# A hybrid decoder layer on eight cores: the residual as an input of its own, and the heads' attention products copied by ScalarE

## The chip, the cores and the metric

The kernel runs on the 8 cores of one Trainium2 chip. Every core runs the same program on its own share of the tokens, and nothing is passed between cores. The time is that of the slowest core, in microseconds of device time; a run is one execution of all eight.

A core has five engines with a queue of instructions each: TensorE (PE, matrix products), VectorE (DVE), ScalarE (ACT), GpSimd (POOL) and SyncE (SP, here only an issuer of transfers). Each queue is worked off in the order in which it was written; the queues meet at semaphores only. Transfers that SP, ACT or POOL issue run on the core's 16 DMA engines.

## The reference

One layer of a hybrid decoder, for a prompt of 512 tokens and 8 single tokens of other sequences. What matters here, cut down:

```python
u = _rmsnorm(hp, g_mix[i])
q, k, v, z, xbc, dt = _split_proj(u, w_in[i])
o_attn = _attn_out(_prompt_diff_attn(q, k, v, lam), w_subln[i], lam_init)
...
y, st = _ssd_chunked(xs, dtv, a, bm, cm)
o_ssm = _ssm_out(y, xs, d_skip[i], z, w_ssm_norm[i])
mix = jnp.concatenate([o_attn, o_ssm.astype(o_attn.dtype)], axis=-1)
...
h = h + mix @ w_out
u = _rmsnorm(h, g_ffn)
h = h + jnp.square(jax.nn.relu(u @ w_up)) @ w_down
e = _rmsnorm(p_l @ w_ple, w_ple_norm) * jax.nn.sigmoid(h @ w_ple_gate)
return h + e
```

The `h` of `h = h + mix @ w_out` is the layer's input itself. On a core it is needed for the core's own 64 prompt tokens, its one single token and one empty column: 66 columns, called `ht`, the residual.

## The kernel before

**Weights.** All weights are cut into units of 1 MB (128 partitions x 2048 numbers), 205 of them, in the order in which they are used. SP loads each unit into a buffer `raw`. ACT makes a first half `wh` of it (a copy in a shorter format, line 538), DVE the second half `wl` (the difference, line 848), and PE multiplies with both: lines 1385 and 1433 for products over all 516 columns of the input, 1445 and 1449 for products over the core's own columns. When PE has done a unit, its buffer is free, and SP may load the next unit into it (the wait in line 513). In the second part the ring has 11 `raw` buffers.

**Steps.** The program is a list of steps, one or a half unit each, and each engine's code walks over the same list with a function `side(s)` for the extra work of step `s`. In the first part the units are X, Q, Z, C, B, then K and V (8 units each, two steps a unit: products with the first half, then with the second). `S_V` is V's first step. In the second part, from step `S_TWO`, come two small units (PLE), then OUT (16, the product with `w_out`), UP (64), DN (64) and GT (16).

**Attention, beside the V units.** For head h PE makes the scores (line 1679, from the keys `kt`), DVE and ACT the softmax, PE turns the weights (line 1669, into the first 256 columns of PSUM bank 6) and ACT copies them as `wt` (line 711). PE turns the V rows (line 1658) and ACT copies them as `vtok` (line 718). PE makes the head's product (line 1648, 64 columns further right in bank 6), and a copy brings it into `ot`, called `xo` in the profile (line 1150). PE does not turn the next weights but one, nor make the next product, before the product copied earlier has left the bank. In the same steps ACT and POOL multiply the 16 cache pages of V (lines 728 and 1343), which POOL fetches by gathers, and DVE sums them (line 1126).

**The residual.** `ht` lies over the place of the keys `kt`, so it can be loaded only when all scores are made and the keys are stored. Line 740 loads it on ACT's queue in step `S_TWO + 1` out of the 516 columns of the input `x`, in 16 x 128 pieces of 264 bytes. DVE adds the first output product to it in line 1209. One buffer of the weights' ring, `K_SLOT`, lies over the keys too; the fifth unit of the second part goes there, and the function `wait_dead` makes SP wait for the last scores (line 453), the new token's product and the stored keys before it loads it.

Of the kernel before, what the change touches and what calls it, by code (L numbers as in the profile page):

```python
# [37 lines left out]
ACT = mybir.ActivationFunctionType  # L38
# [5 lines left out]
KT = D_MODEL // P  # L44
OWN = SEQ // NCORES
PREV = SEQ - OWN
TU = SEQ + 4
TH = TU // 2
N = OWN + 2
# [3 lines left out]
NH, DK, AW = 8, 64, 1024  # L53
# [49 lines left out]
S_C, S_K, S_V, S_TWO = (AT[(k, 0)] for k in ("C", "K", "V", "PLE"))  # L103
# [16 lines left out]
K_SLOT = 14  # L120
# [9 lines left out]
def ring(first, later):  # L130

    return [first[w % len(first)] if w < W_TWO else later[(w - W_TWO) % len(later)] for w in range(len(UNITS))]


SLOT, HSLOT = ring(RAW_FIRST, RAW_LATER), ring(HI_FIRST, HI_LATER)
# [60 lines left out]
def build(nc, d, d_out):  # L196
    with ExitStack() as ctx:
# [8 lines left out]
        def at(name, shape, where, dt=F32):  # L206
            return nc.alloc_sbuf_tensor_at(name, [P] + shape, dt, offset=where)[:]
# [39 lines left out]
        ht = at("ht", [KT, N], r_x + 2 * CHUNK)  # L247
# [94 lines left out]
        ps = ctx.enter_context(nc.psum_tensor("ps", [P, 8, 512], F32))  # L342

        def sem(name):
            return ctx.enter_context(nc.semaphore(name))

        def sems(name, n):
# [52 lines left out]
        q_bl, a_mm, a_sc, a_nm, a_ex, a_r, b_mm, b_cp, v_turned, v_rows, c_mm, o_cp, v_own = (sem(n) for n in (  # L400
            "q_blocks", "scores", "scores_read", "neg_max", "exp_done", "row_factors", "weights_turned",
            "weights_copied", "v_turned", "v_rows", "attn_product", "attn_copied", "v_own"))
# [6 lines left out]
        h_in, h_res, h3_f = sem("own_x_landed"), sem("h_ready"), sem("h3_ready")  # L409
# [4 lines left out]
        k_out_done, v_out_done = sem("k_stored"), sem("v_stored")  # L414
# [25 lines left out]
        def halves(w):  # L440

            return [slice(0, UNIT)] if 1 < w < len(UNITS) - 1 else [slice(0, UNIT // 2), slice(UNIT // 2, UNIT)]
# [5 lines left out]
        def wait_dead(eng, slot):  # L448

            if slot in DEAD_AT:  # L450
                eng.wait_ge(tiles_dead, DEAD_AT[slot])
            if slot == K_SLOT:
                eng.wait_ge(a_mm, NH)
                eng.wait_ge(sn_prod, 1)
                eng.wait_ge(k_out_done, 16)

        def wait_read(eng, f):

            eng.wait_ge(psum_read[f % 2], f // 2 + 1)
# [27 lines left out]
        AV_AT = {min(S_V + 2 * h + 4, S_TWO + 1): h for h in range(NH)}  # L487
# [12 lines left out]
        @block.sync  # L500
        def _(sp):
            sp.dma_start(gmix, d["g_mix"]).then_inc(g_in, 16)
            for c, tiles in enumerate(X_CHUNKS):
                tiles = slice(tiles.start, tiles.stop)
                sp.dma_start(xt[:, tiles], d["x"][:, tiles]).then_inc(x_in[c], 16)
                if c in (0, 2):
                    for w in range(2):
                        part_ = halves(w)[c // 2]
                        sp.dma_start(raw[SLOT[w]][:, part_], d["w"][w][:, part_])\
                            .then_inc(start_landed[w] if c else landed[SLOT[w]], 16)  # L510
            for w in range(2, len(UNITS)):
                if BEFORE[w] is not None:
                    sp.wait_ge(unit_done, BEFORE[w] + 1)
                elif w >= W_TWO:
                    wait_dead(sp, SLOT[w])
                for i, part_ in enumerate(halves(w)):
                    sp.dma_start(raw[SLOT[w]][:, part_], d["w"][w][:, part_])\
                        .then_inc(end_landed if i else landed[SLOT[w]], 16)
            sp.wait_ge(f_y2, 1)
            sp.dma_start(d_out["y"][:, Y_DVE:], et[:, Y_DVE:]).then_inc(out_done, 16)  # L520
# [3 lines left out]
        def _(act):  # L524
            A = act.activation
# [67 lines left out]
            def side(s):  # L593
# [10 lines left out]
                if s in OWN_END:  # L604
                    g = OWN_END[s]
                    kd, _, us = OWN_GROUPS[g]
                    rows, width = (NC_ - 3, 256) if kd == "C" else (OWN + 1, 512)
                    act.wait_ge(unit_done, W[us[-1]] + 1)
                    if g >= 2:
                        act.wait_ge(own_turned, g - 1)  # L610
                    A(tok[g % 2][0:rows, 0:width], ps[0:rows, 6, 0:width], ACT.Copy).then_inc(own_cp, 1)
# [79 lines left out]
                h, odd = divmod(s - (S_V - 1) + 2, 2)  # L691
# [9 lines left out]
                h, odd = divmod(s - (S_V - 1), 2)  # L701
# [4 lines left out]
                h, odd = divmod(s - (S_V + 1), 2)  # L706
# [5 lines left out]
                if kind == "Vlo":  # L712
                    wait_read(act, FULL[("V", t)])
                    A(vo[:, t], xr[t % 2][:, 3 + PREV:3 + PREV + N], ACT.Copy).then_inc(v_own, 1)
                h, odd = divmod(s - (S_V + 2), 2)
                if 0 <= h < NH and not odd:
                    act.wait_ge(v_turned, h + 1)
# [16 lines left out]
                if s == S_TWO:  # L734
                    act.wait_ge(v_own, NH)
                    act.dma_start(d_out["v"], vo).then_inc(v_out_done, 16)
                if s == S_TWO + 1:
                    act.wait_ge(k_out_done, 16)
                    act.wait_ge(c_mm, NH)
                    act.dma_start(ht, d["x"][:, :, PREV:PREV + N]).then_inc(h_in, 16)  # L740
                if s == S_TWO + 2:

                    act.wait_ge(o_cp, NH)
# [18 lines left out]
            for s in range(STEPS + 3):  # L762
                if s <= S_TAIL and s not in (S_TWO - 1, S_TWO):
                    hi_upto(AHEAD[s] + {1: 3, 3: 1}.get(s, 0))
                if s <= S_TAIL:
                    side(s)
# [72 lines left out]
        def _(dve):  # L839
# [71 lines left out]
            def side(s):  # L911
# [231 lines left out]
                    tt(mix[:, tiles, 1], ot[:, tiles], mix[:, tiles, 0].bitcast(F32), ALU.subtract).then_inc(mixa_lo, 1)  # L1143


                if s in AV_AT:
                    h = AV_AT[s]
                    dve.wait_ge(c_mm, h + 1)
                    o0 = 4 * OWN
                    dve.tensor_copy(ot[:, h, 0:OWN], ps[:, 6, o0:o0 + OWN]).then_inc(o_cp, 1)  # L1150
                h, odd = divmod(s - (S_V - 1), 2)
                if 0 <= h < NH and not odd:
                    i = slice(h % 2, h % 2 + 1)
# [14 lines left out]
            for s in range(STEPS + 3):  # L1168
                if s <= S_TAIL and s not in (S_TWO - 1, S_TWO):
                    lo_upto(AHEAD_LO[s] + {1: 3, 3: 1}.get(s, 0))  # L1170
                if s <= S_TAIL:
                    side(s)
# [190 lines left out]
        def _(pe):  # L1363
# [139 lines left out]
            def side(s):  # L1503

                if s - 1 in OWN_END:

                    g = OWN_END[s - 1]
                    kd, _, us = OWN_GROUPS[g]
                    n, m = (NC_, NC_ - 3) if kd == "C" else (N, OWN + 1)
                    pe.wait_ge(own_cp, g + 1)  # L1510
                    if g:
                        pe.wait_ge(own_sum, g)
                    if kd == "C":
                        pe.wait_ge(dt_vec, DT_AB)
                    for c in range(len(us)):
                        last = mm(ps[:, 7, c * n:(c + 1) * n], tok[g % 2][0:m, c * P:(c + 1) * P], ident[0:m, 0:n],
                                  start=True, stop=True)
                    last.then_inc(own_turned, 1)
# [244 lines left out]
def tables(core):  # L1763

    import numpy as np
    f = np.float32
    r, c = np.arange(P)[:, None], np.arange(P)[None, :]
    out = np.zeros((P, T_N), f)
    out[:, T_AT["ident"]] = r == c
    out[:, T_AT["tri_gt"]] = r > c  # L1770
    out[:, T_AT["tri_le"]] = r <= c
    out[:, T_AT["sident"]] = (r % OWN) == np.arange(OWN)[None, :]
    pos = np.arange(SEQ) - PREV + OWN * core
    t = np.arange(OWN)[None, :]
    out[:, T_AT["maskw"]] = (r <= OWN + t) & (pos[WIN * P:] >= 0)[:, None]
    q = OWN * core + (r % OWN)
    dist = q - pos[None, :]
    out[:, T_AT["dist"]] = np.where((dist >= 0) & (pos[None, :] >= 0), dist, FAR)
    age = PAST - (P * np.arange(PAGES)[None, :] + r)
    slope = np.repeat(np.array(SLOPES), 2) / SCALE  # L1780
    out[:, T_AT["sbias"]] = (-age[:, :, None] * slope[None, None, :]).reshape(P, -1)
    out[:, T_AT["valid"]] = (pos >= 0).reshape(4, P).T
    out[:, T_AT["sel16"]] = (r % NSH) == np.arange(NSH)[None, :]
    out[:, T_AT["hcol"]] = np.stack([np.arange(P) < DK, np.arange(P) >= DK], 1)
    return out
# [86 lines left out]
```

## Time and profile before

| what | value |
|---|---|
| median of 3 runs | 965.29 us (964.96 to 967.69) |
| profiled execution | 962.77 us |
| its span, slowest core (7) | 961.2 us; the eight cores 942.5 to 961.2 |
| PE busy | 900.3 us (94%) |
| DVE busy | 689.2 us (72%) |
| ACT busy | 528.3 us (55%) |
| POOL busy | 117.2 us (12%) |
| moved by DMA | 242.3 MB, 252 GB/s over the span |

The span runs from a core's first instruction to its last; the time of an execution has some 1.5 us more. The profile is a page on the slowest core; the trace behind it can be asked for any core, engine, line or stretch of time. In a timeline an entry such as [2.43 <-DVE xo L1150] says how long the engine sat idle before the instruction, and which work ended that. A busy PE is not a PE at its peak, and idle time of an engine that nothing waits for costs nothing.

### The profile page before, as it was taken

To read this page: it belongs to the slowest core of one execution; us is meant where nothing else is said; L and a number is where in the kernel's file an instruction comes from. 1 tells how busy PE (TensorE), PEld (TensorE's weight loads), DVE (VectorE), ACT (ScalarE), POOL (GpSimd) and SP (SyncE) were. 2 spreads that over 40 slices of the span, in tenths; PEclk is the share of its full clock that TensorE was granted. 3 is DMA by queue.
4 is the path that set the end of the run, shared out by engine and by line. 5 is a ranking of instruction groups with operands and counts; after the bars stand their busy time and mean duration, and the time that the engine had idled before them with its cause. 6 is when DMAs were issued, how large, how long until landed. Compare 5 with 4: busy or idle time off the path is not lost.

```text
span 961.2 us, 14593 instructions; the slowest of 8 cores (942.5 to 961.2 us)
## 1 busy us (share of the span) xinstructions
PE 900.3 (94%) x5317; PEld 662.8 (69%) x5317; DVE 689.2 (72%) x574; ACT 528.3 (55%) x516; POOL 117.2 (12%) x111
## 2 busy tenths in 40 slices
PE   4989999999999999989958999999999999999996
PEld 4867998998899999987524555555555555454453
DVE  4887656366468774657928999888886877777784
ACT  5554634243122224637817767777766666665673
POOL 0011001023237520541000030000000000000000
PEclk9999999999999999999987999999999999999997
DMA  8664635336536573579996999999999999999990
GB/s 270 206 197 170 212 133 186 124 130 72 151 134 214 212 175 119 176 241 315 330 322 197 339 341 343 324 343 340 343 329 341 347 332 332 347 344 328 343 349 33
DMA packets 42021, 242.30 MB, mean 252 GB/s; under 512 B 9184, under 2 KB 9696, under 8 KB 15584
## 3 DMA queue, kind: packets, MB, share of 16 engines
q1 hardware_dynamic: 31104, 220.46, 68.8%
q0 software_dynamic: 4608, 16.78, 5.6%
q10 hardware_dynamic: 6240, 4.13, 1.6%
q8 instruction: 44, 0.72, 0.3%
q14 instruction: 25, 0.20, 0.1%
HBM read 239.19 MB, written 2.17 MB: 251 GB/s over the span
## 4 chain that ended last, share of the span: by engine, by line
PE 66%; DMA 18%; DVE 6%; issue 3%; ACT 3%; another core or an unknown queue 2%; POOL 0%; SPq 0%; ACTq 0%; DVEq 0%; POOLq 0%
PE ps L1385 25%; PE ps L1445 21%; DMA raw<-in_w 15%; PE ps L1449 11%; DVE wl L848 3%; ACT wh L538 2%; DMA page<-in_cache_v,pidx 2%; PE ps L1433 1%; DMA xt<-in_x 1%; PE ps L1499 1%; PE ps L1739 1%; PE ps L1679 1%; PE ps L1669 1%; PE ps L1567 1%
## 5 line engine op out<-in xcount | busy, mean ns | idle before, releaser
L848 DVE TENSOR_TENSOR wl<-raw,wh 128x2048 fp32r<-128x2048 f32 (+1 forms) x209 | 473.5, 2276 | 99.7 <-ACT wh L538 97.6
L538 ACT ACTIVATE wh<-raw 128x2048 fp32r<-128x2048 f32 (+1 forms) x209 | 391.2, 1886 | 101.3 <-DMA raw<-in_w 87.4
L1385 PE MATMUL ps<-uhl,wh 128*128 128x258 f32 x1600 | 205.3, 289 | 15.1 <-ACT wh L538 12.9
L1385 PEld LDWEIGHTS ps<-uhl,wh 128*128 128x128 f32 x1600 | 199.4, 193 | 20.6 <-issue 19.9
L1445 PE MATMUL ps<-wh,u 128*65 128x512 f32 x640 | 161.6, 394 | 1.2 <-ACT wh L538 0.6
L1445 PEld LDWEIGHTS ps<-wh,u 128*65 128x65 f32 x640 | 84.6, 136 | 58.7 <-issue 3.0
L1385 PE MATMUL ps<-uhl,wl 128*128 128x258 f32 x800 | 101.1, 283 | 0.0
L1385 PEld LDWEIGHTS ps<-uhl,wl 128*128 128x128 f32 x800 | 97.7, 189 | 0.5 <-issue 0.5
L1445 PE MATMUL ps<-wh,hid 128*65 128x512 f32 x384 | 96.8, 394 | 1.2 <-ACT wh L538 1.2
L1449 PE MATMUL ps<-wl,u 128*65 128x512 f32 x320 | 87.5, 395 | 2.9 <-DVE wl L848 2.7
L1445 PEld LDWEIGHTS ps<-wh,hid 128*65 128x65 f32 x384 | 51.2, 135 | 39.8 <-issue 5.2
L1449 PEld LDWEIGHTS ps<-wl,u 128*65 128x65 f32 x320 | 42.7, 136 | 35.8 <-issue 7.0
L1445 PE MATMUL ps<-wh,mix 128*65 128x512 f32 x256 | 66.5, 403 | 0.5 <-ACT wh L538 0.5
L1449 PE MATMUL ps<-wl,hid 128*65 128x512 f32 x192 | 53.0, 398 | 5.7 <-DVE wl L848 5.6
L1449 PE MATMUL ps<-wl,mix 128*65 128x512 f32 x128 | 36.1, 405 | 16.7 <-DVE wl L848 16.3
L1445 PEld LDWEIGHTS ps<-wh,mix 128*65 128x65 f32 x256 | 34.6, 138 | 24.4 <-issue 2.6
L1359 POOL TENSOR_TENSOR et<-et,ry 128x396 f32<-128x396 f32 x1 | 1.0, 952 | 382.6 <-DVE ry L1243 382.6
L1449 PEld LDWEIGHTS ps<-wl,hid 128*65 128x65 f32 x192 | 23.6, 135 | 31.8 <-issue 19.3
L931 DVE TENSOR_TENSOR xr<-ps,rstd 128x516 f32<-128x516 f32 x18 | 12.5, 692 | 38.7 <-PE ps L1385 37.2
L1445 PE MATMUL ps<-wh,uhl 128*65 128x512 f32 (+1 forms) x160 | 36.9, 375 | 2.8 <-ACT wh L538 2.8
L602 ACT ACTIVATE cs<-xr,vec 128x512 f32<-128x512 f32 x10 | 8.2, 820 | 56.7 <-DVE xr L931 43.4
L1449 PEld LDWEIGHTS ps<-wl,mix 128*65 128x65 f32 x128 | 17.3, 140 | 31.4 <-issue 21.3
(312 smaller groups left out, 749.8 us busy)
## 6 DMA issues: line engine op xcount, KB each, us to landing
raw<-in_w SPq DMA_DIRECT2D x203, 1024.0 KB, 17.4
xt<-in_x SPq DMA_DIRECT2D x3, 1032.0 KB, 14.7
raw<-in_w SPq DMA_DIRECT2D x6, 512.0 KB, 14.0
xt<-in_x SPq DMA_DIRECT2D x2, 516.0 KB, 8.8
tab<-in_tables ACTq DMA_DIRECT2D x1, 651.0 KB, 8.2
ht<-in_x ACTq DMA_DIRECT2D x1, 528.0 KB, 57.0
st<-in_state ACTq DMA_DIRECT2D x1, 512.0 KB, 9.9
out_ssm_p<-xdd ACTq DMA_DIRECT2D x1, 512.0 KB, 2.8
```

What stands on the lines that cost most here:

```text
L538: A(wh[HSLOT[w]][:, part_], raw[SLOT[w]][:, part_], ACT.Copy).then_inc(hi_done, 1)
L848: tt(wl[SLOT[w]][:, part_], raw[SLOT[w]][:, part_], wh[HSLOT[w]][:, part_].bitcast(F32), ALU.subtract).then_inc(lo_done, 1)
L931: tt(pair(dst, TH), ps[:, bank_pair(f):bank_pair(f) + 2, 0:TH], pair(rstd, TH), ALU.mult)\
L1385: last = mm(ps[:, bank_pair(f) + i, 0:TH], block_of(w, k, lo), uhl[:, k, part_, i * TH:(i + 1) * TH], start=k == 0 and not lo and part_ == ...
L1433: last = mm(ps[:, bank_pair(f) + i, 0:TH], block_of(w, k, lo), uhl[:, k, part_, i * TH:(i + 1) * TH], start=k == 0 and not lo and part_ == ...
L1445: mm(acc, stationary_of(rows[q], part_), moving_of(q, False), start=first and q == 0 and part_ == 0, stop=False)
L1449: last = mm(acc, stationary_of(rows[q], 0), moving_of(q, True), start=False, stop=final and q == len(rows) - 1)
L1499: last = mm(ps[0:m, b + i, 0:TH], wdthl[:, k, 0:m], uhl[:, k, x, i * TH:(i + 1) * TH], start=k == 0 and x == 0, stop=k == KT - 1 and x == 1)
L1567: mm(ps[:, 4 + g], btok[:, c, g], xtok[:, c, cols], start=c == 0, stop=c == 2)
L1669: last = mm(ps[:, 6, c * OWN:(c + 1) * OWN], sco[h % 2][:, c * P:(c + 1) * P], rmat[h % 2], start=True, stop=True)
L1679: mm(ps[:, 4], qbl[h % 2], kt[:, h, 0:SEQ], start=True, stop=True).then_inc(a_mm, 1)
L1739: last = pe.transpose(ps[:, 4 + g % 2, c * N:(c + 1) * N], tok[g % 2][0:N, c * P:(c + 1) * P], ident[0:N, 0:N])
```

## The change

Two edits. The first gives the residual an input of its own, `x_own`, packed to the 66 columns on the host's side, so that a partition's part is one piece of 4224 bytes. SP loads it into `ht` behind the waits of the first unit that goes into `K_SLOT` and ahead of that unit; ACT's load in step `S_TWO + 1` and its two waits are gone. The second moves the copy of each head's product from the end of DVE's side work to ACT, ahead of its copy of the turned V rows.

```diff
                     wait_dead(sp, SLOT[w])
+                    if SLOT[w] == K_SLOT:
+                        sp.dma_start(ht, d["x_own"]).then_inc(h_in, 16)
...
                     A(vo[:, t], xr[t % 2][:, 3 + PREV:3 + PREV + N], ACT.Copy).then_inc(v_own, 1)
+                if s in AV_AT:
+                    h = AV_AT[s]
+                    act.wait_ge(c_mm, h + 1)
+                    o0 = 4 * OWN
+                    A(ot[:, h, 0:OWN], ps[:, 6, o0:o0 + OWN], ACT.Copy).then_inc(o_cp, 1)
...
-                if s == S_TWO + 1:
-                    act.wait_ge(k_out_done, 16)
-                    act.wait_ge(c_mm, NH)
-                    act.dma_start(ht, d["x"][:, :, PREV:PREV + N]).then_inc(h_in, 16)
...
-                if s in AV_AT:
-                    h = AV_AT[s]
-                    dve.wait_ge(c_mm, h + 1)
-                    o0 = 4 * OWN
-                    dve.tensor_copy(ot[:, h, 0:OWN], ps[:, 6, o0:o0 + OWN]).then_inc(o_cp, 1)
...
-            "x": feature_major(x), "p": feature_major(p), "w": w_all, "w_dt": w_dt, "g_mix": np.ascontiguousarray(col(g_mix[0], KT)), "tables": tables(c),
+            "x": feature_major(x), "x_own": feature_major(x[PREV:PREV + N]), "p": feature_major(p), "w": w_all, "w_dt": w_dt, "g_mix": np.ascontiguousarray(col(g_mix[0], KT)), "tables": tables(c),
```

SP's queue where the second part's first units are loaded, before (`raw_54` is the buffer `K_SLOT`; `scores` counts the heads whose scores are made; `input_tiles_dead` counts parts of the input that V's last unit is done with):

```order
L517 DMA raw_53<-in_w 128x2048
L517 DMA raw_44<-in_w 128x2048 [waits unit_multiplied]
L517 DMA raw_45<-in_w 128x2048 [waits unit_multiplied]
L517 DMA raw_48<-in_w 128x2048 [waits unit_multiplied]
L517 DMA raw_54<-in_w 128x2048 [waits scores,new_product,k_stored]
L517 DMA raw_46<-in_w 128x2048 [waits unit_multiplied]
L517 DMA raw_49<-in_w 128x2048 [waits input_tiles_dead]
```

and after:

```order
L519 DMA raw_53<-in_w 128x2048
L519 DMA raw_44<-in_w 128x2048 [waits unit_multiplied]
L519 DMA raw_45<-in_w 128x2048 [waits unit_multiplied]
L519 DMA raw_48<-in_w 128x2048 [waits unit_multiplied]
L517 DMA ht<-in_x_own 128x1056 [waits scores,new_product,k_stored]
L519 DMA raw_54<-in_w 128x2048
L519 DMA raw_46<-in_w 128x2048 [waits unit_multiplied]
L519 DMA raw_49<-in_w 128x2048 [waits input_tiles_dead]
```

The load of `ht` takes over the waits of the unit behind it; nothing else in SP's queue moves.

ACT's queue beside the V units of heads 5 and 6, before (`page` is a cache page of V; `v_turned` counts turned V rows):

```order
L711 ACTIVATE wt_151<-ps 128x256 [waits weights_turned,attn_product]
L714 ACTIVATE vo<-xr_98 128x66 [waits unit_psum_read0]
L728 ACTIVATE page_89<-page_89,ws 128x128 [waits sample_weights,v_page_landed2]
L728 ACTIVATE page_89<-page_89,ws 128x128 x7
L718 ACTIVATE vtok<-ps 128x4x128 [waits v_turned]
L704 ACTIVATE sco_105,asum<-sco_105,anm 128x512 [waits neg_max]
```

and after:

```order
L713 ACTIVATE wt_151<-ps 128x256 [waits weights_turned,attn_product]
L716 ACTIVATE vo<-xr_98 128x66 [waits unit_psum_read0]
L735 ACTIVATE page_89<-page_89,ws 128x128 [waits sample_weights,v_page_landed2]
L735 ACTIVATE page_89<-page_89,ws 128x128 x7
L721 ACTIVATE xo<-ps 128x64 [waits attn_product]
L725 ACTIVATE vtok<-ps 128x4x128 [waits v_turned]
L706 ACTIVATE sco_105,asum<-sco_105,anm 128x512 [waits neg_max]
```

One row is new, between the page's product and the V rows. On DVE the copy of the same head stands before between two pages' sums:

```order
L1126 TENSOR_TENSOR vsum<-vsum,page_88 128x1024 [waits v_page_multiplied,v_page_used]
L1126 TENSOR_TENSOR vsum<-vsum,page_89 128x1024 [waits v_page_multiplied_by_scalar,v_page_used]
L1150 COPY xo<-ps 128x64 [waits attn_product]
L931 TENSOR_TENSOR xr_97<-ps,rstd 128x516 [waits unit_multiplied,v_turned,v_own]
L1126 TENSOR_TENSOR vsum<-vsum,page_90 128x1024 [waits v_page_multiplied,v_page_used]
```

After, that row is gone and the others stand as they did. PE's and POOL's queues hold the same rows in the same order.

## Rows read from the trace of the kernel before

**Rows 1.** The page's part 4: chain of waits by line, shares of the span

```profile
PE ps L1385 25%; PE ps L1445 21%; DMA raw<-in_w 15%; PE ps L1449 11%; DVE wl L848 3%; ACT wh L538 2%; DMA page<-in_cache_v,pidx 2%; PE ps L1433 1%; DMA xt<-in_x 1%; PE ps L1499 1%; PE ps L1739 1%; PE ps L1679 1%; PE ps L1669 1%; PE ps L1567 1%
```

**Rows 2.** The chain in order of time, core 7: start, length, what

```profile
730.54 1.83 PE ps L1445 x8
733.38 28.00 DMA raw<-in_w
```

**Rows 3.** Stretches of core 7: length, busy us by engine, PE's clock, DMA share, GB/s

```profile
core 7: us, PE busy (x) PEld busy (x) DVE busy (x) ACT busy (x) POOL busy (x), PEclk, DMA share, GB/s
448.00:490.00 42.00, 40.90 (x194) 24.55 (x193) 34.50 (x22) 31.64 (x29) 0.99 (x2) 1.00 0.98 327
490.00:530.00 40.00, 23.49 (x99) 13.46 (x98) 22.85 (x21) 17.22 (x14) 0.00 (x0) 0.79 0.75 248
...
600.00:700.00 100.00, 100.00 (x461) 59.58 (x460) 85.07 (x54) 77.23 (x63) 0.00 (x0) 1.00 1.00 338
```

**Rows 4.** Timeline of DVE, core 7: start, length, instruction, [idle before, released by]

```profile
505.48 0.43 DVE L1209 TENSOR_TENSOR ht<-ps,ht 128x264 f32<-128x264 f32 x1 [18.26 <-DMA ht<-in_x]
```

**Rows 5.** Timeline of ACT's queue, core 7: the load of the residual

```profile
448.43 0.64 ACTq L740 DMA_DIRECT2D ht<-in_x  x1
```

**Rows 6.** Spans of the cores and their granted clock

```profile
core 0: 960.6 us, clock 0.986
...
core 4: 948.4 us, clock 0.991
...
core 7: 961.2 us, clock 0.984
```

**Rows 7.** Stretches of core 0, columns as in rows 3

```profile
448.00:490.00 42.00, 40.81 (x192) 24.39 (x191) 34.22 (x22) 31.23 (x28) 0.98 (x2) 1.00 0.98 331
490.00:530.00 40.00, 25.21 (x109) 14.55 (x108) 24.48 (x21) 19.30 (x16) 0.00 (x0) 0.83 0.82 271
```

**Rows 8.** Stretches of core 4, columns as in rows 3

```profile
448.00:490.00 42.00, 41.98 (x193) 26.23 (x193) 35.03 (x24) 29.47 (x27) 0.98 (x2) 0.94 0.96 326
490.00:530.00 40.00, 38.92 (x186) 23.26 (x185) 37.15 (x31) 30.89 (x27) 0.00 (x0) 1.00 1.01 365
```

**Rows 9.** Waits of SP's queue (total, times, longest), and timeline of PE, core 7

```profile
SPq L453 <- PE ps L1679: 18.4, 1, 18.4
...
424.22 1.08 PE L1669 MATMUL ps<-rmat,sco 128*128 128x64 f32 x8 [2.43 <-DVE xo L1150]
425.13 1.34 PE L1679 MATMUL ps<-kt,qbl 128*128 128x512 f32 x2
```

**Rows 10.** The page's part 6, two loads: KB each, us from issue to landing

```profile
ht<-in_x ACTq DMA_DIRECT2D x1, 528.0 KB, 57.0
st<-in_state ACTq DMA_DIRECT2D x1, 512.0 KB, 9.9
```

**Rows 11.** A stretch of core 5, columns as in rows 3

```profile
490.00:530.00 40.00, 28.89 (x126) 17.02 (x126) 30.20 (x25) 23.63 (x21) 0.00 (x0) 0.83 0.78 254
```

**Rows 12.** Timelines of ACT, DVE and PE, core 0, around the fifth head's product

```profile
421.55 0.57 ACT L718 ACTIVATE vtok<-ps 128x512 f32<-128x512 f32 x1
...
423.49 0.21 DVE L1150 COPY xo<-ps 128x64 f32<-128x64 f32 x1
...
423.84 1.08 PE L1669 MATMUL ps<-rmat,sco 128*128 128x64 f32 x8 [2.71 <-DVE xo L1150]
```

**Rows 13.** Line 714, core 7: duration in ns (least, median, most), first and last start

```profile
L714 ACT ACTIVATE vo<-xr x8: 247/248/252, 343.9 to 441.8; 128x66 f32<-128x66 f32 x8
```

**Rows 14.** A stretch of core 7 right after the stall, columns as in rows 3

```profile
520.00:530.00 10.00, 9.46 (x45) 5.46 (x43) 8.92 (x9) 7.16 (x5) 0.00 (x0) 1.00 1.03 308
```

**Rows 15.** Timelines of POOL and PE, core 7, around the cache pages' sum

```profile
439.86 1.90 POOL L1343 TENSOR_TENSOR page<-page,ws 128x1024 f32<-128x1024 f32 x1 [10.06 <-DMA page<-in_cache_v,pidx]
...
445.27 1.84 PE L1626 MATMUL ps<-ones,vsum 128*128 128x1 f32 x16
...
450.49 0.62 PE L1449 MATMUL ps<-wl,phl 128*65 128x512 f32 x2
```

## Prediction, made before the changed kernel was run

> **What bounds the kernel now.** I read the chain of waits by line first [rows 1]: matrix products lead it, and transfers of the weights are 15% of it. In order of time that share is not spread evenly. Up to about 733 us the chain hops from product to product; from there on it is made of long pieces "DMA raw<-in_w", the first of them 28 us [rows 2]. So the end of the run is set by when the last weights arrive. The stretches say why [rows 3]: on core 7 the DMA engines are busy all of 600 to 700 us (share 1.00) and bring 338 GB/s. Each weights unit is 1 MB (1.049 million bytes), so that is 3.10 us a unit. The order of the day is then simple: a pause of any engine costs time only where it keeps the queue of weights from running at 338 GB/s.
>
> There is one such place. DVE waits 18.3 us for the residual `ht` [rows 4]; its transfer is issued at 448.4 us [rows 5] and lands 57.0 us later [rows 10], at 505.4. Behind DVE stand its second weight halves, behind these PE, and behind PE the 11 weight buffers, so SP may load nothing. The stretches of core 7 show both costs: 327 GB/s in 448 to 490 us, while the residual's small packets mix with the weights, and 248 GB/s in 490 to 530 us, when the queue ran dry [rows 3].
>
> The metric is the slowest core, so I read the others too. Spans are 960.6 us (core 0), 948.4 (core 4) and 961.2 (core 7) [rows 6]. Core 0 shows the same dip, smaller [rows 7]. Core 4 shows none: its PE is busy 38.92 of the 40 us from 490 to 530 [rows 8]. The same program, with almost no stall, was some 12 us faster.
>
> **Part 1, the residual.** The change takes the strided load of `ht` off ACT's queue and loads a packed copy from SP's queue, ahead of the fifth unit of the second part. That place is behind the wait for the last scores, where SP sits 18.4 us [rows 9]; after it the load and eight more units go out. What goes: DVE's wait. The last scores end at 425.13 + 1.34 = 426.5 us [rows 9], by part 2 about 1.7 us sooner. Even if the packed load needed the same 57 us from 424.8, it would land at 481.8, before DVE asks for it (505.5 less 18.3 is 487.2 [rows 4]). Since a load of nearly the same size (512 KB, `st`) landed in 9.9 us [rows 10], I take about 10. What is next late there: the second halves of the weights, which run on at PE's pace.
>
> The cost is bytes: 528 KB are 0.54 MB, 1.6 us at 338 GB/s, ahead of the units that follow. The same bytes were moved before, only later, so the sum of bytes is unchanged and this counts as nothing. Its cover is the stock of weights that landed early; without it the 1.6 us would show.
>
> What comes back is the transfer time that was lost, not the stall. On core 7, against 338 GB/s: 42 us at 327 lose 11 x 42 / 338 = 1.4 us, 40 us at 248 lose 90 x 40 / 338 = 10.7 us; together 12.1 us. On core 0: 7 x 42 / 338 = 0.9, and 67 x 40 / 338 = 7.9, 8.8 us in all [rows 7]. Core 4 gains 12 x 42 / 338 = 1.5 us in the first stretch, but in 490 to 530 us it moved 365 GB/s [rows 8] while core 5 had 254 [rows 11]. It used bandwidth that its stalled neighbour left; that goes when nobody stalls: 27 x 40 / 338 = 3.2 us lost, 1.7 us net.
>
> The Trainium skill's page "HBM Reference", section Specifications (TRN2), says that the two cores of a domain share its bandwidth and gives some 358 GB/s to each. The trace agrees that they share (365 beside 254), but shows 338 with the engines full. By 358 the terms of core 0 would be 27 x 42 / 358 + 87 x 40 / 358 = 12.9 us; the measured rate decides.
>
> The skill also speaks against such a move: "DMA: Bandwidth & Descriptors", Rules for kernel authors, says that spreading transfers over issuing engines brings no bandwidth, as all run on the same 16 DMA engines. By it alone a change of queue would be worth nothing. Here the rows put the gain in when the load starts and in its packets, and 57 us against 9.9 us for the same size on ACT's own queue shows that.
>
> **Part 2, the copies.** Eight copies of a head's product (PSUM, 128x64) leave DVE, 0.21 us each [rows 12], and go to ACT ahead of its copy of the turned V rows. On ACT the nearest row is a 128x66 copy of 0.248 us [rows 13]; the bounds are 0.21 and, for 128x512 from PSUM, 0.57 [rows 12]. I take 0.25: 8 x 0.25 = 2.0 us more on ACT over some 95 us, and 0.64 us of issue less [rows 5]. ACT already waits there for the turning that PE runs right behind the product, so its new wait ends earlier than its old one; queued behind it are the V rows, the page products and the first halves of the weights, none of them later by more than the copy. At the last head ACT now waits for the same product for which its load waited.
>
> One copy stands on the path. On core 0 the fifth copy runs on DVE at 423.49 us, because DVE first waits for a cache page; PE, idle 2.71 us, starts the turning of the weights of head 6 at 423.84 right after it, and the last scores behind that free SP [rows 12]. ACT reached its copy of the V rows at 421.55, so its product copy would stand there and end at 421.8: PE starts at about 421.95, 1.9 us earlier, and with it SP. Bounds: nothing, if ACT is as late as DVE; 2.7 us, all of PE's idle time. On core 7 PE is idle 2.43 us there [rows 9]; in the same proportion, 1.7 us. All weights after it start that much earlier, so it counts in full.
>
> **The sum.** Core 0: 960.6 - 8.8 - 1.9 = 949.9 us. Core 7: 961.2 - 12.1 - 1.7 = 947.4. Core 4: 948.4 + 1.7 = 950.1 at most, less what it too gains in part 2. The other five come out below these by the same steps. The slowest core is then near 950. The profiled execution took 962.77 us for a span of 961.2; with the same 1.5 us around it, 951.5, so 11.3 us less. The median of the runs shown is 965.29, 2.5 us over that execution: 954.0.
>
> **The rivals.** *The whole stall comes back.* If weights were not the bound, 18.3 + 1.9 us would go: 945 us. Against it: in 490 to 530 us transfers still ran at 248 GB/s on core 7, and later the engines are full [rows 3]. *The queue runs shallow.* Without the stall PE stays close behind the weights while the residual steps of the output product run; few loads are then in flight, as after the stall, when 520 to 530 us moved 308 GB/s [rows 14]. If that lasts 40 us, 30 x 40 / 338 = 3.6 us of the gain are lost: 957.6; 70 us would give 960. For it: SP may load again only as PE frees buffers, and PE then does so no faster than it works; against it, core 4 ran through the same place at 365 [rows 8]. *The late load was hidden anyway*, as transfers make up for it: 965. Full engines cannot make up, which speaks against it. *Slower: the last cache pages.* PE's sum over the pages (line 1626) starts at 445.27 us on core 7; POOL's last page product before it waits 10.06 us for its gather [rows 15]. The residual and the weights, now some 2 us earlier, press on that gather, and PE, all remaining units behind it, waits. By then SP has ten units out, 31 us, and 1.6 us of residual: enough from 424.8 to about 457 us. PE ends its last small unit at 451.1 [rows 15], so a delay under 6 us costs nothing; beyond it, each us costs one. To be slower than before by 3 us the gather must come 6 + 11.3 + 3, some 20 us, later: 968 us.
>
> **How the numbers follow.** The forecast gets 0.70 (950 to 957.5), the shallow queue 0.13 (957.5 to 961), the whole stall 0.07 (945), hidden 0.05, the late pages 0.05. From 947 to 960 lie the forecast and most of the shallow queue; the rest of that case and the other three, about 2 in 10, stay out. A measurement of this kernel can tell some 0.3%, 2.9 us, from no change, so faster means under 962.4: 0.70 + 0.13 + 0.07 - 0.01 = 0.89; the same 0.06; slower 0.05.
>
> **What the profile after would show.** Right: no wait of DVE for `ht`; 490 to 530 us at 320 GB/s or more on all cores; the end of the chain still of weights; PE's idle time before line 1669 under 1 us; the eight copies on ACT at 0.2 to 0.3 us. Wrong: a new idle time of PE between 440 and 530 us, for pages or for first halves on ACT; or a rate of all cores below 330 GB/s from 530 us on, which would say that 338 was only to be had while some stood still.

## The result, and the profile after

The changed kernel takes 955.2 us at the median of four runs. Three of them took 951.35 to 955.89 us; the fourth (999.49 us) fell into a slower state that kernels here show at times, and ratios and the medians further down leave such runs out. The kernel before takes 965.1 us on the same chip: a ratio of 0.9885, interval 0.9855 to 0.9914, so 8 to 14 us less. The profiled execution took 951.35 us for a span of 949.7.

The page's part 6, the residual's load on the slowest core, which was 57.0 us from issue to landing [rows 10]:

```profile
ht<-in_x_own SPq DMA_DIRECT2D x1, 528.0 KB, 5.1
```

Its issue, from the timeline of SP's queue on core 7; before, ACT's queue issued it at 448.43 [rows 5]:

```profile
424.04 0.33 SPq L517 DMA_DIRECT2D ht<-in_x_own  x1
424.42 5.47 SPq L519 DMA_DIRECT2D raw<-in_w  x5
```

Stretches of core 7 (columns as in rows 3):

```profile
core 7: us, PE busy (x) PEld busy (x) DVE busy (x) ACT busy (x) POOL busy (x), PEclk, DMA share, GB/s
448.00:490.00 42.00, 42.00 (x188) 26.87 (x189) 34.02 (x23) 27.90 (x27) 0.98 (x2) 0.89 0.97 318
490.00:530.00 40.00, 39.45 (x188) 23.57 (x186) 36.99 (x30) 30.29 (x26) 0.00 (x0) 1.00 1.00 341
600.00:700.00 100.00, 100.00 (x460) 59.51 (x459) 83.89 (x53) 75.58 (x62) 0.00 (x0) 1.00 1.00 338
```

and of cores 0 and 4:

```profile
core 0: us, PE busy (x) PEld busy (x) DVE busy (x) ACT busy (x) POOL busy (x), PEclk, DMA share, GB/s
448.00:490.00 42.00, 42.00 (x192) 26.11 (x193) 35.36 (x25) 29.46 (x28) 0.98 (x2) 0.94 1.00 341
490.00:530.00 40.00, 39.30 (x186) 23.53 (x185) 36.89 (x29) 31.18 (x27) 0.00 (x0) 1.00 1.00 343
...
core 4: us, PE busy (x) PEld busy (x) DVE busy (x) ACT busy (x) POOL busy (x), PEclk, DMA share, GB/s
448.00:490.00 42.00, 42.00 (x191) 26.65 (x191) 34.29 (x23) 28.98 (x27) 0.98 (x2) 0.91 0.98 324
490.00:530.00 40.00, 39.46 (x188) 23.57 (x187) 36.84 (x31) 30.03 (x26) 0.00 (x0) 1.00 1.00 343
```

From 490 to 530 us every core now moves 340 to 343 GB/s, where core 7 had 248, core 0 271 and core 4 365 [rows 3, 7, 8]. One figure of core 7 went the other way: 448 to 490 us, 318 after 327, at a lower clock (0.89 after 1.00). That is the trace of the second edit, and the experiments come back to it.

The end is as before: the last long pieces of the chain of core 0 are weights (start, length, what; compare rows 2):

```profile
838.78 28.20 DMA raw<-in_w
...
872.70 30.50 DMA raw<-in_w
```

Spans (compare rows 6); cores 0 and 7 lost 11 to 12 us, core 4 has 1 us more:

```profile
core 0: 949.7 us, clock 0.990
...
core 4: 949.4 us, clock 0.988
...
core 7: 949.4 us, clock 0.989
```

Around the fifth head's product on core 0 (compare rows 12), the copy on ACT:

```profile
419.22 2.44 ACT L735 ACTIVATE page<-page,ws 128x128 f32<-128x128 f32 x8 [6.04 <-DMA page<-in_cache_v,pidx]
421.57 0.20 ACT L721 ACTIVATE xo<-ps 128x64 f32<-128x64 f32 x1
```

and PE:

```profile
421.92 1.55 PE L1667 MATMUL ps<-rmat,sco 128*128 128x64 f32 x8 [2.26 <-ACT xo L721]
423.25 2.02 PE L1677 MATMUL ps<-kt,qbl 128*128 128x512 f32 x2
```

The turning starts 1.9 us sooner (421.92 after 423.84), but it takes 1.55 us where it took 1.08, and from its start to the end of the last scores 3.35 us pass where 2.09 did, at a granted clock of 0.55 after 0.93. The residual goes out at 425.46 us, so the last scores were done only some 0.7 us earlier than before (the first unit that waits for them went out at 426.12 then, and at 425.84 now, behind the residual).

### The profile page after: what moved, and what is told of

It is laid out like the page before. It is cut to its first block, busy times and chain, and to the rows that moved or that the text cites. A ratio compares the mean times of both kernels' runs of the same rounds, so it can differ in the third digit from the quotient of the medians.

```text
span 949.7 us, 14591 instructions; the slowest of 8 cores (939.1 to 949.7 us)
## 1 busy us (share of the span) xinstructions
PE 900.7 (95%) x5317; PEld 660.4 (70%) x5317; DVE 693.3 (73%) x566; ACT 529.3 (56%) x524; POOL 112.8 (12%) x111
## 4 chain that ended last, share of the span: by engine, by line
PE 60%; DMA 24%; DVE 6%; issue 4%; ACT 4%; POOL 0%; SPq 0%; DVEq 0%; ACTq 0%; POOLq 0%
PE ps L1383 25%; DMA raw<-in_w 19%; PE ps L1443 18%; PE ps L1447 10%; DMA page<-in_cache_v,pidx 4%; DVE wl L851 3%; ACT wh L540 2%; DMA xt<-in_x 1%; PE ps L1497 1%; PE ps L1737 1%; PE ps L1565 1%; DVE vsum L1129 1%; PE ps L1677 0%; PE ps L1691 0%; ACT page L735 0%
## 5 line engine op out<-in xcount | busy, mean ns | idle before, releaser
L1383 PE MATMUL ps<-uhl,wh 128*128 128x258 f32 x1600 | 202.9, 287 | 15.9 <-ACT wh L540 14.1
L1383 PEld LDWEIGHTS ps<-uhl,wh 128*128 128x128 f32 x1600 | 197.0, 191 | 21.5 <-issue 20.8
L1447 PEld LDWEIGHTS ps<-wl,hid 128*65 128x65 f32 x192 | 22.9, 136 | 35.6 <-issue 25.2
L785 ACT ACTIVATE tok<-ps 65x512 f32<-65x512 f32 x32 | 18.6, 587 | 33.4 <-PE ps L1447 32.5
```

What stands on the lines that cost most here:

```text
L785: A(tok[g % 2][OWNED], ps[OWNED, (g + 2) % 4], ACT.Copy).then_inc(tok_cp, 1)
L1383: last = mm(ps[:, bank_pair(f) + i, 0:TH], block_of(w, k, lo), uhl[:, k, part_, i * TH:(i + 1) * TH], start=k == 0 and not lo and part_ == ...
L1447: last = mm(acc, stationary_of(rows[q], 0), moving_of(q, True), start=False, stop=final and q == len(rows) - 1)
```

## The experiments

Each set of runs stood beside the kernel before on its own chip (961.2, 960.5, 958.1 and 956.4 us), so ratios are compared. I call the wait for the last scores the gate; behind it eight weights units go out at once or as V ends, and the ninth waits for PE to free a buffer. Landings of units are read from the semaphore events of their transfers in the trace.

### One edit at a time

The residual alone: the eight copies go back to the end of DVE's side work.

```diff
-                if s in AV_AT:        # ACT
-                    act.wait_ge(c_mm, h + 1)
-                    A(ot[:, h, 0:OWN], ps[:, 6, o0:o0 + OWN], ACT.Copy).then_inc(o_cp, 1)
+                if s in AV_AT:        # DVE
+                    dve.wait_ge(c_mm, h + 1)
+                    dve.tensor_copy(ot[:, h, 0:OWN], ps[:, 6, o0:o0 + OWN]).then_inc(o_cp, 1)
```

> The changed kernel with the eight product copies back on VectorE behind the turned V rows: the residual's own input in the weights' queue alone. Theory (the 264-byte rows of the late residual slowed the weights' queue, and the rest of the gain is the earlier gate): the stretch 490 to 530 us stays at 340 to 343 GB/s on every core and the residual still lands in about 5 us; the queue's gate opens 0 to 2 us later than with the copies on ScalarE, so 0 to 2 us above the changed kernel, 955 to 957 us. Rival (the copies' place brings a good part of the gain): 3 us or more above it, 958 us or later.

The copies alone: the kernel before with the opposite of this diff, the residual untouched.

> The kernel before with only the product copies moved to ScalarE, the residual still read late as a slice of x in 264-byte rows. Theory: VectorE stalls on the residual for its full time (some 18 us on the cores that had it), the rate in 490 to 530 us falls to some 250 GB/s on a stalled core, and only the gate's 0 to 2 us are gained: 963 to 965 us. Rival (the copies bring a good part): 960 us or below.

The changed kernel beside them:

> The changed kernel once more, as the mark for the runs beside it: 954 to 956 us, 340 to 343 GB/s in 490 to 530 us. Theory and rival agree here.

| run | median us | ratio to before, interval |
|---|---|---|
| residual alone | 951.2 | 0.9892 (0.9878 to 0.9906) |
| copies alone | 954.2 | 0.9933 (0.9917 to 0.9949) |
| both, the changed kernel | 951.1 | 0.9898 (0.9884 to 0.9913) |

The residual alone brings everything. The copies alone bring 0.7%, far more than the 0 to 2 us expected, and on top of the residual they bring nothing, where the prediction counted 1.9 us. The traces point to one cause for both.

First, why the copies bring nothing on top. The gate opens 2.6 us earlier with them (mean of eight cores 422.9 us against 425.5, by the first unit behind it). That is one execution of each; over all profiled kernels with the ring's order of before it is 422.3 us with the copies on ACT (seven) and 424.0 with them on DVE (four). But the critical chain then runs elsewhere. Core 0, residual alone (start, length, what):

```profile
420.75 1.91 POOL page L1341
...
423.65 0.22 DVE xo L1148
...
424.01 1.94 PE ps L1667 x8
425.95 1.81 PE ps L1677 x2
427.76 9.12 PE ps L1431 x66
```

and the changed kernel:

```profile
419.81 6.57 DMA page<-in_cache_v,pidx
...
426.66 15.26 DMA page<-in_cache_v,pidx
...
442.05 1.91 POOL page L1341
...
444.12 1.24 DVE vsum L1129
...
445.49 2.86 PE ps L1624 x16
448.35 1.81 PE ps L1646 x8
```

The copy has left the chain, and the last gathers of cache pages stand in it, 15.3 us the longest. PE comes earlier to the pages' sum (line 1624) but the pages don't: in the changed kernel of this set PE reaches it at 440.4 us on the mean of eight cores, and DVE's last addition of a page ends at 442.4, against 444.3 and 442.2 with the residual alone. PE waits there on all eight cores of the changed kernel's first profile, 0.6 to 4.4 us, on seven of eight in the second, and on none with the residual alone. On six of the eight cores in the first profile the 4 us behind the sum then have a mean granted clock of 0.50 to 0.56. The sum and the product behind it, changed kernel, core 0:

```profile
445.49 2.86 PE L1624 MATMUL ps<-ones,vsum 128*128 128x1 f32 x16 [2.26 <-DVE vsum L1129]
448.21 1.95 PE L1646 MATMUL ps<-wt,vtok 128*128 128x64 f32 x8
```

and before, without idle time, at 2.4 GHz:

```profile
444.88 1.84 PE L1626 MATMUL ps<-ones,vsum 128*128 128x1 f32 x16
446.78 1.08 PE L1648 MATMUL ps<-wt,vtok 128*128 128x64 f32 x8
```

In 448 to 452 us the granted clock of this core is 0.50, that is 1.2 GHz, and PE frees the ninth unit's buffer at 454.4 us, against 452.3 with the residual alone. On the mean of eight cores the ninth goes out at 451.5 us (changed kernel, same set) and 451.2 (residual alone): the 2.6 us of the gate are gone by then. On core 7 of the first profile the ninth goes out at 457.7, 3.4 us before the eighth has landed, and the queue runs thin:

```profile
456.00:460.00 4.00, 4.00 (x21) 2.42 (x21) 2.29 (x1) 2.99 (x6) 0.00 (x0) 0.83 0.79 246
```

Second, why the copies alone do so much. On six of the eight cores DVE then has no wait for the residual at all. Core 3, the waits of DVE (total, times, longest):

```profile
DVE ht L1209 <- DMA ht<-in_x: 18.8, 1, 18.8
```

its load, and that of core 7, which doesn't wait (KB, us to landing; one line from each core):

```profile
ht<-in_x ACTq DMA_DIRECT2D x1, 528.0 KB, 57.1
...
ht<-in_x ACTq DMA_DIRECT2D x1, 528.0 KB, 6.8
```

The same load, in the same queue, of the same 264-byte packets. What differs is how much of the weights is queued beside it, the backlog. The two cores that stall, 3 and 4, are the two on which PE did not sit idle at the pages' sum; on the six others the ninth unit was late, the queue ran empty, and the residual slipped through the gap.

### The backlog

The earlier gate without the new residual: the copies alone, and two neighbours in the ring's order exchanged, so that one unit more can go out ahead of the gate.

```diff
-RAW_LATER = [SPARE, V_RAW[4], V_RAW[5], V_HI[5], K_SLOT, V_RAW[6], 7, 8, 9, 10, V_RAW[7]]
+RAW_LATER = [SPARE, V_RAW[4], V_RAW[5], V_HI[5], V_RAW[6], K_SLOT, 7, 8, 9, 10, V_RAW[7]]
```

> The kernel before with the product copies on ScalarE and the two neighbours in the ring's order exchanged; the residual is still read late in 264-byte rows. Theory (how long the load takes is set by the backlog of weights when its packets come: 7 us of it or more made 54 to 57 us, 1 to 2 us made 6 to 16 in the run of the copies alone): the units go out some 3 us earlier, the backlog is under 4 us on every core, the load lands within 33 us and VectorE waits on no core, or on one: 0.989 to 0.991 of before. Rival (the copies gain by the earlier gate only, and the stall stays on two cores or more): 0.9925 or more.

It measured 0.9903 (0.9878 to 0.9928), as the theory has it, though two cores still wait (11.2 and 3.0 us), and not one at most; on these two the load took 49.1 and 40.9 us, over the 33 expected. The cores of three kernels, sorted by the time from the ninth unit's issue to the eighth's landing:

| backlog when the ninth is queued, us | cores (before, copies alone, this run) | residual, issue to landing, us |
|---|---|---|
| 6.2 to 10.6 | 6, 2, 0 | 55.1 to 58.0 |
| 4.3 to 5.0 | 2, 0, 2 | 39.5 to 49.1 |
| 3.6 | 0, 1, 0 | 33.3 |
| 1.9 to 2.6 | 0, 3, 2 | 11.7 to 17.2 |
| below 1.3 | 0, 2, 4 | 6.1 to 7.4 |

A small packet waits its turn behind an 8 KB packet as long as there are any; when there are none it doesn't. On core 0 of the kernel before the first and the last packet of the load start 49.7 us apart. The Trainium skill's page "DMA: Bandwidth & Descriptors", section Queues, rings and completion order, says that a DMA engine serves its queues in turn, packet by packet. The trace agrees: 128 packets an engine, each behind 8192 bytes at 338 / 16 GB/s, give an estimate of 49.6 us.

### The packets or the place

Late but packed: the changed kernel with the packed input loaded from ACT's queue in step `S_TWO + 1`.

```diff
-                        sp.dma_start(ht, d["x_own"]).then_inc(h_in, 16)
...
+                    act.dma_start(ht, d["x_own"]).then_inc(h_in, 16)   # ACT, s == S_TWO + 1
```

> The changed kernel with the packed residual loaded where the old one was: late, on ScalarE's queue, at some 440 to 453 us. Packing alone, without the early place. Theory (what made the load slow is that 2048 packets of 264 bytes take turns with the weights' packets of 8 KB): 128 packets take few turns, the load lands within some 12 us also behind a full weights' queue, VectorE doesn't wait, and the time is the changed kernel's, 0.988 to 0.991 of before. Rival (the early place is what helps): VectorE still waits several us, and the time is 0.993 or more of before.

Early but strided: the old slice at the new place.

```diff
-                        sp.dma_start(ht, d["x_own"]).then_inc(h_in, 16)
+                        sp.dma_start(ht, d["x"][:, :, PREV:PREV + N]).then_inc(h_in, 16)
```

> The changed kernel, but the residual read as a slice of x in 264-byte rows, at the new early place ahead of a unit in the weights' own queue. The place alone, without packing. Theory: in one queue nothing takes turns, the 2048 packets pass in some 6 us as where they had the engines to themselves, VectorE doesn't wait; the weights behind them start some 4 us later than with the packed input, of which part is made up: 0.989 to 0.993 of before. Rival (small packets cost what they cost wherever they run): landing after 40 us or more, or a time within 0.4% of before.

The packed one, late, page part 6:

```profile
ht<-in_x_own ACTq DMA_DIRECT2D x1, 528.0 KB, 7.7
```

The strided one, early:

```profile
ht<-in_x SPq DMA_DIRECT2D x1, 528.0 KB, 9.2
```

Late but packed measured 0.9881 (0.9860 to 0.9903), the changed kernel's time, and DVE waits on no core: packing is enough, and the early place adds nothing that these runs can tell. Early but strided measured 0.9924 (0.9903 to 0.9945), 3.4 us more at the medians of the same set, though DVE's wait is gone there too. The small packets' own time explains only a part of that: in the trace the 2048 packets of 264 bytes held a DMA engine for 2.5 to 3.5 us in all (mean of a core's 16 engines, over the eight cores), the changed kernel's 128 packets of 4224 bytes for 1.7 to 2.0, some 1 us less. Where the rest comes from is not shown; the run's interval overlaps that of the changed kernel's second set (0.9884 to 0.9913).

The rule weighed in the prediction, from the Trainium skill's page "DMA: Bandwidth & Descriptors", Rules for kernel authors, that a choice of issuing engine brings no bandwidth, agrees with the packed load: on ACT's queue the kernel is as fast as with SP's.

### Early, on the old queue

Can the old load simply be issued earlier? The kernel before with one edit: ACT issues it behind the last head's exponential.

```diff
                       accum_out=asum[:, h % 2:h % 2 + 1]).then_inc(a_ex, 1)
+                    if h == NH - 1:
+                        act.wait_ge(a_mm, NH)
+                        act.wait_ge(sn_prod, 1)
+                        act.wait_ge(k_out_done, 16)
+                        act.dma_start(ht, d["x"][:, :, PREV:PREV + N]).then_inc(h_in, 16)
...
-                    act.dma_start(ht, d["x"][:, :, PREV:PREV + N]).then_inc(h_in, 16)
```

> The kernel before with one edit: ScalarE issues the old load of the residual (264-byte rows, its own queue) right behind the last head's exponential, some 18 us earlier than before; the product copies stay on VectorE. Theory (what costs is that VectorE waits, not that small packets run beside the weights): the load still takes 50 to 57 us, lands at 480 to 490 us, VectorE waits 0 to 5 us instead of 18, 490 to 530 us runs at 320 GB/s or more, and the time is 0.989 to 0.994 of before. Rival (the small packets themselves slow the weights' stream): 0.997 or more of before though the wait is gone.

0.9974 (0.9959 to 0.9989), the rival's number, but not by its mechanism. DVE no longer waits for the residual, which landed after 32 to 36 us, sooner than the 50 to 57 expected. ACT's timeline on core 4 shows a new wait in its place:

```profile
447.87 11.08 ACTq L741 DMA_DIRECT2D out_v<-vo  x1
459.11 3.71 ACT L538 ACTIVATE wh<-raw 128x2048 fp32r<-128x2048 f32 x2 [10.71 <-issue]
```

The store of V is the next transfer on ACT's queue. Its issue takes 0.34 us in the kernel before; behind the unfinished 2048 packets it takes 11.08 us (8.4 to 12.9 on the eight cores), and ACT makes no first halves meanwhile. PE idles:

```profile
463.44 1.16 PE L1740 MATMUL ps<-tab,tok 66*128 66x66 f32 x8 [8.52 <-ACT tok L783]
```

So the store was moved six steps down the same queue:

```diff
-                if s == S_TWO:
+                if s == S_N + 2:
                     act.wait_ge(v_own, NH)
                     act.dma_start(d_out["v"], vo).then_inc(v_out_done, 16)
```

> The kernel before with the residual's old load issued early on ScalarE's queue, as in the run of the early place alone, and the store of V, which there held ScalarE for 11 us behind the 2048 packets, moved some 20 us later on the same queue. Theory (that run's gain was lost to ScalarE standing at the store's issue, not to the small packets beside the weights): the store's issue takes under 1 us, no wait for the residual, and the time falls to 0.989 to 0.993 of before. Rival (the small packets themselves cost the weights' stream about 10 us): 0.996 or more.

Line 741 again, core 2 (ns):

```profile
L741 ACTq DMA_DIRECT2D out_v<-vo x1: 343/343/343, 467.3 to 467.3; - x1
```

The load was still under way there (it landed at 488.0 us): the store doesn't wait for all the packets ahead of it, and some 20 us later it no longer stands. 0.9936 (0.9915 to 0.9957): most of the stall's price is back, between the two numbers expected. What is left to the residual alone (0.9892) is 0.4%, some 4 us, as with the strided load above; the small packets' extra 1 us on the engines does not explain it, and its cause stays open.

### What a stall costs

A pause of DVE at the old place, without small packets: operations on a tile that is no longer needed.

```diff
                         dve.wait_ge(h_in, 16)
+                        for _ in range(13 if n == 0 else 0):   # 26 in the second run
+                            step(tt(yt, yt, yt, ALU.max))
```

> The changed kernel with 13 operations on a dead tile on VectorE (about 9 us) where it used to wait for the residual: the old stall on every core at half its length, without small packets. Theory (a stock of units in flight covers a short stall): 2 to 3 us above the changed kernel, as the 7.5 us wait on core 2 of the kernel before went with 322 GB/s in 490 to 530 us: 0.991 to 0.993 of before. Rival (a stall of VectorE is paid in full): 9 us, 0.998 or more. Rival (not the stall but the small packets cost): nothing, 0.990 or less.

> The same with 26 operations (about 18 us), the old stall at its full length on every core. Theory: the stream loses what the stall exceeds the stock by, 9 to 12 us, 490 to 530 us runs at 240 to 270 GB/s, and the time is that of before, 0.998 to 1.002. Rival (paid in full): 18 us, 1.007 or more. Rival (the small packets cost): 5 us or less, under 0.995.

DVE on core 0 with 13 operations:

```profile
490.26 10.45 DVE L1208 TENSOR_TENSOR yt<-yt 128x528 f32<-128x528 f32 x13
500.82 0.43 DVE L1209 TENSOR_TENSOR ht<-ps,ht 128x264 f32<-128x264 f32 x1
```

with 26:

```profile
487.82 21.01 DVE L1208 TENSOR_TENSOR yt<-yt 128x528 f32<-128x528 f32 x26
508.94 0.43 DVE L1209 TENSOR_TENSOR ht<-ps,ht 128x264 f32<-128x264 f32 x1
```

The pauses came out longer than meant, 10.4 and 21.0 us. They measured 0.9957 (0.9931 to 0.9983) and 1.0085 (1.0063 to 1.0107): above 0.989, about 6 and 19 us. Both theories' sizes miss, mine (2 to 3 and 9 to 12) by more than the longer pauses explain, and with 26 operations the eight cores moved 184 to 199 GB/s in 490 to 530 us, where 240 to 270 were expected. The landing of the 26th unit behind the gate, some way past the stall, shows what a pause costs:

| kernel, core | DVE goes on at, us | 26th unit lands, us | later by, us |
|---|---|---|---|
| changed, 0 | 488.9 | 517.3 | 28.4 |
| 13 operations, 0 | 500.8 | 523.4 | 22.6 |
| 26 operations, 0 | 508.9 | 531.6 | 22.7 |
| before, 0 | 503.2 | 526.1 | 22.9 |
| before, 7 | 505.5 | 529.6 | 24.1 |

After a stall the stream restarts with DVE, some 23 us behind; without one it has 28 (means of eight cores: 22.2 and 22.0 with the pauses, 27.7 in the changed kernel). So 5 to 6 us of these stalls are covered, and the rest is paid. For 26 operations that makes 531.6 - 517.3 = 14.3 us on core 0; the other 4 to 5 of the measured 19 are not explained (the kernel without a pause was not in that set). The stall of the kernel before cost 526.1 - 517.3 = 8.8 us on core 0 and 529.6 - 518.5 = 11.1 on core 7. The small packets add nothing that shows on top of that: on core 0 the 26th unit lands as long after DVE as behind a pause without them (22.9 and 22.6 us).

### Trying for more

The changed kernel with the exchange of the ring's neighbours:

> The changed kernel with two neighbours in the order of the ring's slots exchanged: the unit whose slot comes free with the last V tile goes ahead of the one whose slot comes free with the last product copy (the residual goes with the latter, as before). Theory (the weights' stream sets the end, and it starts at the gate of that copy): the first of the two units can start some 4 us ahead of the gate, and the end comes 2 to 3 us earlier, 952 to 953.5 us. Rival (what sets the end lies behind the stream, or the stream is already full ahead of the gate): no change, 954.5 to 956 us.

0.9893 (0.9879 to 0.9908): the rival's number. The first unit goes out some 3.4 us earlier on the mean of the cores, and PE again waits at the pages' sum, up to 4.9 us. Then also the sum moved one step later:

```diff
-                if s == S_TWO + 1:     # PE's sum, and DVE's use of it
+                if s == S_TWO + 2:
...
-                if s == S_TWO + 2:     # ACT's square
+                if s == S_TWO + 3:
...
+            pool.wait_ge(v_used, PAGES)
             pool.wait_ge(c_mm, NH)
```

> The changed kernel with the exchanged neighbours in the ring, and PE's sum over the cache pages (and what VectorE and ScalarE do with it) one step later, behind the second small unit; GpSimd's clearing of the token buffers waits for the last page's sum itself. Theory (the earlier start of the weights was given back because PE now reached the page sum before the pages, sat idle 2 to 5 us there and went on at half the clock): no idle time of more than 1 us at the sum, a granted clock of 0.95 or more in 444 to 460 us, the unit behind the small ones issued 2 to 4 us earlier, and 2 to 3 us off the end: 0.985 to 0.988 of before. Rival (the stock of loaded units covered that loss, and the end hangs on the stream alone): 0.989 to 0.991, as the changed kernel.

0.9904 (0.9877 to 0.9930): the rival's number again. The idle time at the sum is gone, but not the low clock on every core: on core 0 PE waits in smaller portions elsewhere, for ACT's copies and DVE's halves, and the queue is nearly empty at 456 us:

```profile
444.00:460.00 16.00, 14.05 (x50) 9.46 (x50) 13.20 (x9) 9.83 (x12) 1.56 (x3) 0.50 0.84 302
456.00:460.00 4.00, 4.00 (x11) 2.21 (x12) 2.47 (x2) 1.18 (x2) 0.00 (x0) 0.50 0.37 158
```

The theory is not refuted by this. In 444 to 460 us the granted clock was 0.89 to 1.00 on four cores (2, 3, 5, 7), whose spans are 931.7 to 938.8 us, and 0.50 to 0.71 on the other four, with 940.9 to 946.2; the slowest core sets the time. What the clock alone is worth stays open, as a core may also gain by a neighbour that stands: before, core 4 moved 365 GB/s while core 5 moved 254 [rows 8, 11].

No version was faster than the changed kernel by more than the measurement tells.

## Why the prediction was right and where it missed

954.0 us were predicted and 955.2 measured; the profiled execution was to take 951.5 and took 951.35. The total holds, but one of its two parts failed, so that the total fits this closely is in part luck.

- **The bound** held: long pieces of weights end the chain, and the engines are full at 338 GB/s from 600 us on.
- **Part 1**, the sum of what transfers had lost, held. By its terms alone the slowest core would have been core 0 at 960.6 - 8.8 = 951.8, 9.4 us less than the slowest of before; the residual alone measured 9.9 us less. Core by core in the changed kernel, from the first unit behind the gate to the landing of the third last weights transfer: core 0 10.5 us less (8.8 predicted), core 7 10.1 (12.1), core 4 0.3 more (1.7).
- **The landing** in about 10 us was 5.1 (3.6 to 6.2 on the cores where the trace tells it); the rest of the step did not hang on it.
- **When the load starts and its packets**, named together as the cause of the 57 us, was half right. The packets are enough (0.9881 packed and late). A late start matters only where the weights' backlog is deep, which the prediction did not see: it took 57 us as the price of this load as such.
- **Part 2 failed**, at the words "so it counts in full". The copy of 0.2 us, its place, its end (421.8 predicted, 421.77) and PE's start (421.95 against 421.92) were as worked out. What failed is that the 1.9 and 1.7 us go on to the end. On core 0 the gate opened only 0.7 us earlier, as PE's turning and scores took 1.3 us longer at the lower clock (3.35 after 2.09 us), and the first weights unit went out 0.3 us earlier; over all cores the runs of both kinds differ by 2.6 us at the gate, by 0.2 us the other way at the ninth unit, and by nothing in time. The pages' gathers set the pace instead.
- **The sign** "PE's idle time before line 1669 under 1 us" missed: 2.26 us on core 0, as PE itself came to that place earlier and ACT stood 6.04 us at a cache page. The sign for wrong, a new idle time of PE for pages between 440 and 530 us, did appear: 0.6 to 4.4 us at the pages' sum on all cores, on two of them just before 440 us. Before, two cores had one, 0.2 and 1.8 us.
- **The slower rival**, late cache pages, thus happened in part. Its cover of about 6 us was worked out from ten units in SP's queue, but only eight go out before the ninth waits for PE; by the trace the ninth went out 2.8 to 7.8 us before the eighth had landed. That was enough: no time was lost against the residual alone, but the gate's gain was.
- **The sum** came out because the slowest core's gain in part 1 was larger by about what part 2 was missing: core 0 gained 10.5 + 0.3 where 8.8 + 1.9 stood.
- The shallow queue did not occur: 340 to 343 GB/s on all cores in 490 to 530 us.

## What to carry to other kernels

Pack a small operand that is read beside a full stream of large transfers: here the same 528 KB took 3 to 11 us in long rows and up to 58 in rows of 264 bytes, and how long depended on the backlog beside it. A stall is worth what it exceeds the stream's stock by, so read the stock (here 5 to 6 us) before pricing a stall. And before counting an earlier start in full, ask which wait that is now hidden ends next: here it was the gather of the last cache pages.

## What was not expected of the hardware

- One load of 2048 packets of 264 bytes took from 6.1 to 58.0 us on its own queue, in step with the backlog of weights on the other queue.
- ACT stood at the issue of a store 8.4 to 12.9 us, where it takes 0.34, soon after 2048 small packets had been put on its queue; some 20 us later it took 0.34 us again, though the packets were not all through.
- Idle times of PE of 2 to 5 us were mostly followed by a granted clock of 0.50 (1.2 GHz) for several us: the pages' sum took up to 3.55 us where it takes 1.84.
